# Splitting an expert weight unit in one instruction of 2048 columns on each engine instead of two of 1024

**Trace summary.** One profiled execution on the slowest core, in us unless ns is written; L12 is line 12 of the kernel. 1 busy time (PEld: TensorE's weight loads), 2 busy tenths in 40 slices (PEclk: granted clock), 3 DMA queues, 4 the chain that ended last, 5 costly groups with the idle time before them and its releaser, 6 DMA issues.

```text
span 1534.1 us, 21310 instructions
## 1 busy us (share of the span) xinstructions
PE 1446.5 (94%) x7318; PEld 1225.1 (80%) x7318; DVE 1163.3 (76%) x1511; ACT 892.0 (58%) x1149; POOL 81.0 (5%) x88
## 2 busy tenths in 40 slices
PE   5689999999899999979999999999999999999996
PEld 4579878888799988868878888888788887887875
DVE  3486664555676557879899899898998998989976
ACT  2434344434452343447777677777776777777763
POOL 0050000000023150010000000000000000000000
PEclk9799999999998999979999999999999999999998
DMA  9553545555532321569999999999999999999931
GB/s 356 126 165 132 168 159 188 184 192 188 170 110 65 101 83 56 160 218 336 350 346 352 339 336 371 323 352 338 351 353 330 348 367 325 349 341 344 367 143 42
DMA packets 279100, 380.49 MB, mean 248 GB/s; under 512 B 25058, under 2 KB 229506, under 8 KB 278786
## 3 DMA queue, kind: packets, MB, share of 16 engines
q1 hardware_dynamic: 262784, 373.34, 71.9%
q10 hardware_dynamic: 16258, 6.37, 1.6%
HBM read 378.62 MB, written 1.05 MB: 247 GB/s over the span
## 4 chain that ended last, share of the span: by engine, by line
PE 86%; DVE 8%; issue 3%; ACT 2%; ACTq 1%; DMA 0%; DVEq 0%; SPq 0%
PE bank L1438 25%; PE bank L1440 25%; PE bank L1439 25%; PE bank L1857 2%; DVE weights_lo L910 2%; DVE weights_lo L1375 2%; PE bank L1682 1%; PE bank L1903 1%; PE bank L1667 1%; PE bank L1757 1%; ACTq L625 1%; ACT weights_hi L844 1%; DVE hT_lo L974 1%; PE bank L1669 0%; PE bank L1562 0%
## 5 line engine op out<-in xcount | busy, mean ns | idle before, releaser
L1375 DVE TENSOR_TENSOR weights_lo<-raw_weights,weights_hi 128x1024 fp32r<-128x1024 f32 x526 | 615.7, 1220 | 61.8 <-ACT weights_hi L844 57.4
L844 ACT CAST weights_hi<-raw_weights 128x1024 fp32r<-128x1024 f32 x526 | 525.5, 1054 | 121.4 <-PE bank L1440 120.8
L910 DVE TENSOR_TENSOR weights_lo<-raw_weights,weights_hi 128x1024 fp32r<-128x1024 f32 x184 | 232.7, 1312 | 59.9 <-ACT weights_hi L576 59.0
L1438 PE MATMUL bank<-weights_hi,gathered_hi 128*128 128x512 f32 x704 | 275.1, 391 | 0.2
L1440 PE MATMUL bank<-weights_lo,gathered_hi 128*128 128x512 f32 x704 | 275.1, 391 | 0.0
L1439 PE MATMUL bank<-weights_hi,gathered_lo 128*128 128x512 f32 x704 | 274.2, 390 | 0.0
L576 ACT CAST weights_hi<-raw_weights 128x1024 fp32r<-128x1024 f32 x184 | 182.9, 1053 | 93.5 <-PE bank L1440 59.5
L1438 PE MATMUL bank<-weights_hi,hiddenT_hi 128*128 128x512 f32 x440 | 180.5, 410 | 0.0
L1440 PE MATMUL bank<-weights_lo,hiddenT_hi 128*128 128x512 f32 x440 | 172.9, 393 | 0.0
L1439 PE MATMUL bank<-weights_hi,hiddenT_lo 128*128 128x512 f32 x440 | 171.3, 389 | 0.0
L1438 PEld LDWEIGHTS bank<-weights_hi,gathered_hi 128*128 128x128 f32 x704 | 132.2, 188 | 28.1 <-DVE weights_lo L1375 0.6
(11 more groups left out here) (260 smaller groups left out, 1768.8 us busy)
## 6 DMA issues: line engine op xcount, KB each, us to landing
raw_weights<-in_fe_w_gate SPq DMA_DIRECT2D x176, 512.0 KB, 4.6
raw_weights<-in_fe_w_up SPq DMA_DIRECT2D x176, 512.0 KB, 5.6
raw_weights<-in_fe_w_down SPq DMA_DIRECT2D x176, 512.0 KB, 4.9
raw_weights<-in_ga_w_in SPq DMA_DIRECT2D x32, 512.0 KB, 8.3
raw_weights<-in_mb_w_in SPq DMA_DIRECT2D x32, 512.0 KB, 4.4
raw_weights<-in_fd_w_gate SPq DMA_DIRECT2D x22, 512.0 KB, 4.0
raw_weights<-in_fd_w_up SPq DMA_DIRECT2D x22, 512.0 KB, 5.0
raw_weights<-in_fd_w_down SPq DMA_DIRECT2D x22, 512.0 KB, 4.2
```

What stands on the lines that cost most here:

```text
L844: a.copy(whi[:, (U_MOE + j) % HIS, half], raw[:, s, half]).then_inc(hi_ready, 1)
L910: d.tensor_tensor(wlo[:, slot_of(u), half], raw[:, slot_of(u), half], whi[:, u % HIS, half].bitcast(F32), ALU.subtract).then_inc(lo_ready, 1)
L1375: d.tensor_tensor(wlo[:, s, half], raw[:, s, half], whi[:, (U_MOE + j) % HIS, half].bitcast(F32), ALU.subtract).then_inc(lo_ready, 1)
L1438: m.matmul(o, sh, mh, start=start, stop=False, **kw)
```

**Timings so far.**

| what | us |
|---|---|
| measured, median of 3 | 1532.64 |
| profiled execution, span | 1534.1 |
| PE busy | 1446.5 (94%) |
| PE weight loads | 1225.1 (80%) |
| DVE busy | 1163.3 (76%) |
| ACT busy | 892.0 (58%) |
| DVE L1375, lower part in the expert loop, x526 | 615.7, 1220 ns each |
| ACT L844, rounding in the expert loop, x526 | 525.5, 1054 ns each |

**Computes.**

```python
def swiglu(h, w_gate, w_up, w_down):
    return (jax.nn.silu(h @ w_gate) * (h @ w_up)) @ w_down

def moe_swiglu(h, router, w_gate, w_up, w_down):
    logits = (h @ router).astype(jnp.float32)
    top_v, top_i = lax.top_k(logits, TOP_K)
    probs = jax.nn.softmax(top_v, axis=-1)
    combine = jnp.sum(jax.nn.one_hot(top_i, N_EXPERTS, dtype=jnp.float32) * probs[..., None], axis=-2)
    ...
    for e in range(N_EXPERTS):
        out = out + combine[..., e:e + 1] * swiglu(h, w_gate[e], w_up[e], w_down[e])
    return out
```

**Modification.** In the expert loop each of the two splitting steps becomes one instruction over the whole unit. The semaphores still count two per unit, but both counts now come at the end of the instruction, and VectorE waits for the second count before it starts. The prologue's first three expert units, the other layers and the units behind the loop keep their halves. The matmuls' waits are unchanged.

```diff
@@ ScalarE, blocks() of the expert loop
                             act.wait_ge(unit_used, e * FU + (U_MOE + j - HIS + 1))
-                            for half in HALVES:
-                                a.copy(whi[:, (U_MOE + j) % HIS, half], raw[:, s, half]).then_inc(hi_ready, 1)
+                            a.copy(whi[:, (U_MOE + j) % HIS, :], raw[:, s, :]).then_inc(hi_ready, 2)
                             hi_next[0] += 1
@@ VectorE, blocks() of the expert loop
                             s = moe_slot(j)
-                            for n, half in enumerate(HALVES):
-                                dve.wait_ge(hi_ready, e * (2 * FU) + (2 * (U_MOE + j) + n + 1))
-                                d.tensor_tensor(wlo[:, s, half], raw[:, s, half], whi[:, (U_MOE + j) % HIS, half].bitcast(F32),
-                                                ALU.subtract).then_inc(lo_ready, 1)
+                            dve.wait_ge(hi_ready, e * (2 * FU) + (2 * (U_MOE + j) + 2))
+                            d.tensor_tensor(wlo[:, s, :], raw[:, s, :], whi[:, (U_MOE + j) % HIS, :].bitcast(F32),
+                                            ALU.subtract).then_inc(lo_ready, 2)
                             lo_next[0] += 1
```

**Estimate beforehand.** TensorE bounds the expert loop, busy 98.73 of 100 us. Lateness of 2.55 us at 7 boundaries plus 0.9 at the last expert gives 18.7 us; less some 2 us, 1549 us, range 1539 to 1557.

**Outcome.** Change in run time: +1.6%.

The changed kernel took 1559.18 us, the median of four runs (1556.45 to 1561.59). Against runs of the kernel before (1533.14 us) the ratio is 1.0163, 95% interval [1.0136, 1.019]. The profiled execution has a span of 1559.7 us, 25.6 us more than the 1534.1 us of the one before. Timed again later beside the experiments, the changed kernel took 1558.04 us (1552.57 to 1562.45) against 1533.9 us, ratio 1.0141 [1.0099, 1.0183].

What follows compares the result with a forecast made beforehand.

Steps and rivals of the forecast that it cites:

- Steady blocks lose nothing: Regular blocks: the lower part stands about 0.4 us before its use, slack enough for both later starts, so nothing is lost.
- The expert's end: At each expert's end, VectorE would start at about 979.95 instead of 979.04: 0.9 us more wait for TensorE.
- The next expert's first and third unit: After an expert boundary, the first unit split whole is ready about 0.45 us late, and the third again 0.45 us.
- The unit behind the sum into x: VectorE, held by the sum, completes the first following unit at 1012.3; TensorE loads for it at 1011.58: 0.75 us late.
- the list of places: Three places without slack, once per expert: its end, the next expert's first and third units, the unit behind the sum.
- sum of waits: Expert boundaries: 0.9 + 0.45 + 0.45 + 0.75 = 2.55 us, times 7, plus 0.9 at the last expert: 18.7 us.
- 2 us were taken off: From the 18.7 us total, some 2 us off: slips partly absorb each other and longer instructions save a start each.
- the clock of TensorE: No term for it in the prediction; the waits at expert boundaries were counted at their own length only.

**Why the prediction was too low.**

The prediction was 1549 us, with a range up to 1557; the kernel took 1559.18 us, 26.0 us above the 1533.14 of before, where about 16 were forecast. Of the 25 to 26 us, some 18 are waits of TensorE. The rest goes with a lower granted clock of TensorE, for which the prediction had no term, and that is what took the time out of the range.

**The main cause is TensorE waiting at expert boundaries for units that became ready too late, and all but one of the places were forecast.** In a trace of the changed kernel in which the clock stayed up, the expert loop was 18.1 us longer than before, all of it at four kinds of places: an expert's end, the next expert's first blocks, the unit behind the sum into x, and in the last expert the unit behind the splitting of the embedding. With halves kept at these places alone (six of an expert's 33 units, and three more in the last expert) and all other units split whole, the kernel took 1535.86 us against 1533.9, ratio 1.0004 [0.998, 1.0028], and the loop 0.2 us more than before.

**Steady blocks lose nothing: right.** About 0.4 us of slack was read there. The milestones here are the transposes of the hidden block, one pair per block on TensorE; between blocks of one expert, away from the places above, their distance changed by a few hundredths of a us. A cost of every long instruction is refuted: with 213 of VectorE's 263 left no loss showed, and with eight alone the kernel took 1553.11 us.

**The expert's end, 0.9 us more each: right, but for the last one.** It was 0.86 us at seven boundaries. The wait of 1.27 us became 2.13 us. At the last expert it was 0.43 us and not 0.9, since the wait there was already 1.70 us. Rounding whole is enough for it: with ScalarE whole and VectorE in halves the 0.86 us were the same.

**The next expert's first and third unit, 0.45 + 0.45 us: the places were right, the sum a little high.** The two together cost 0.69 us. They vanished with VectorE in halves: it is the second half of the lower part that TensorE need not have waited for.

**The unit behind the sum into x, 0.75 us: right in kind, a little high.** It was 0.67 us, and it went away when that unit was put back to halves.

**The step that failed first: the list of places was not complete.** In the last expert ScalarE and VectorE are also held by the splitting of the embedding. Three units are rounded and formed right behind it, and TensorE waited 2.13 us for the first one, 1.95 us more in the milestones. The prediction had read only one ordinary boundary. That its sum of waits, 18.7 us before anything was taken off, is so near the measured 18.1 is in part luck: an ordinary boundary lost 2.2 us and not 2.55, the last end 0.43 and not 0.9, and the place left out about made up for it.

**The step that failed second: 2 us were taken off** because slips would absorb each other and the shorter instructions would help. They did not. The slips sum: the milestones never win back a tenth of a us in an ordinary expert, where TensorE is busy 98.7% of the time. The saved starts are real (2.29 for 2.36 us on VectorE, 1.92 for 2.0 on ScalarE) and land in idle time. The Trainium skill, Perfetto Trace Analysis, section Optimizing Scalar/DVE Operations, puts the overhead of an instruction with its data in SBUF at about 60 ns on VectorE and 93 ns on ScalarE; the differences here, 0.07 and about 0.08 us, agree with that. It offers both sides of this case: larger operations can help a saturated engine, and where the engines are not saturated "but are causing bubbles on other engines, breaking up instructions may allow work to be completed sooner". By the traces this kernel is the second kind: VectorE's busy share in the loop is 89%, but TensorE's is 98.7%.

**The step that failed third, and that takes the time out of the range: the clock of TensorE, a term put at nothing.** The prediction counted a wait as costing its own length; with that alone the kernel would have taken 1533.1 + 18.1 = 1551 us, inside the range. Behind a wait of 2.13 us the granted clock sometimes fell for part of the next 4 us (0.57 instead of 1.00; 12 matmuls started instead of 18). In one trace of the changed kernel that happened at three of seven boundaries, about 1.3 us each beyond the waits, and the loop was 21.9 us longer; in the other at none, and it was 18.1 us longer. The clock outside the loop takes part too: in eight runs of the changed kernel the mean granted clock was 0.967 to 0.976, in 28 of the one before 0.971 to 0.980. Compared at equal clock the changed kernel is 18.8 us slower (an estimate, by a straight line through those 28 runs), close to the 18.1 us of waits; the other 7 us or so go with the lower clock. With only the last unit of each expert whole it happened at six of seven, 1.5 to 1.6 us each, so that 6.4 us of waits became 15.8 us. With the last two units in halves the wait was 1.32 us, and the clock stayed up at all seven, as it does in the kernel before. The Trainium skill, TensorE: Matmul & The Clock Gate, section Why this matters for your kernels, warns of idle gaps between bursts of matmuls because the clock then falls, but of longer gaps than these. The traces agree in kind and not in size: here it fell behind gaps of 2.13 us, and the measurement decides.

**What stays open.** It is open how the share of the lower clock divides between falls at the boundaries, which come with the change, and falls ahead of the loop, which do not. Only two runs of the changed kernel were traced, with 21.9 and 18.1 us in the loop. The part ahead of the loop ended anywhere from 693.6 to 705.2 us in the eight traces, in no order by how much was changed, but later where the granted clock in it was lower (0.96 down to 0.94). So by how much the time missed the range is partly luck: three of the eight runs of the changed kernel, 1552.57, 1554.2 and 1556.45 us, lay inside it. Why the clock fell behind some waits of 2.13 us and not behind others was not settled either.

**What to carry to other kernels.**

Merging two instructions into one saves a start on its engine, and takes away the overlap of a half in flight: the consumer starts one half later at each link of the chain. Before merging, look not at a steady block but at the places where the stream of the merged engine is held up by something else (a stage boundary, an accumulation, a side task), and add the lateness of each; the long form can be kept everywhere else for nothing. Where the bound engine is TensorE, a wait that grows from 1.3 to 2.1 us should be priced above its own length: here the clock fell behind 14 of 28 such waits at ordinary boundaries, at 1.3 to 1.6 us each.

**What the runs showed of the hardware that was not expected.**

- The length of a wait alone does not decide whether TensorE's granted clock falls behind it: the same program has it at some boundaries and not at others. With a wait of 2.13 us it happened at 14 of 28 ordinary boundaries in the four traces that have that wait (3, 0, 5 and 6 of seven); with waits of 1.27 to 1.33 us at none of 28 in four others. In the last expert it happened behind none of seven more waits of 2.13 us (four at its end, three behind the embedding). A fall costs 1.5 to 1.6 us where nothing else waits behind it, and 1.3 us more than the waits where units are late behind it: at those three boundaries the short wait for the first unit is missing among TensorE's matmul waits (12 instead of 15), so the slower matmuls took up part of it.
- The same kernel, timed 13 and 15 times, spread over 10 us (1529.77 to 1540.07, and 1529.97 to 1540.24), and the mean granted clock goes with it: 0.980 in the run of 1529.97 us, 0.971 in that of 1540.24. About the straight line of time against clock the 28 runs scatter by 1.2 us. A difference of a few us between two single traces is no evidence for a change; the distances between milestones inside the traces repeated to a few hundredths of a us away from the clock's falls.
